# GLA and mLSTM heads: the products of a head's result issued by kind over its four tiles instead of tile by tile

## The edit

The four tiles' products, 16 in all, are issued by kind: first the two prompt products of every tile, then the four products of the samples, then the four folds. The products themselves, their operands, their banks, the waits ahead of them and the counting of `o_psum` are as before.

```diff
-            for f in range(4):
-                bk, c = B[4 + f], slice(f * P, (f + 1) * P)
-                mm(bk[:, 0:256], vrow[:, 0, c], att[:, 0:256], start=True, stop=False)
-                mm(bk[:, 128:256], vrow[:, 1, c], att[:, 256:384], start=False, stop=False)
-                mm(bk[:, S0:T], vs[96:128, c], att[96:128, 384:416], start=False, stop=False)
-                mm(bk[:, S0:T], state_rows(ml)[:, c], core.fold[:], start=False, stop=True).then_inc(s["o_psum"], 1)
+            cols = [slice(f * P, (f + 1) * P) for f in range(4)]
+            for f, c in enumerate(cols):
+                mm(B[4 + f][:, 0:256], vrow[:, 0, c], att[:, 0:256], start=True, stop=False)
+                mm(B[4 + f][:, 128:256], vrow[:, 1, c], att[:, 256:384], start=False, stop=False)
+            for f, c in enumerate(cols):
+                mm(B[4 + f][:, S0:T], vs[96:128, c], att[96:128, 384:416], start=False, stop=False)
+            for f, c in enumerate(cols):
+                mm(B[4 + f][:, S0:T], state_rows(ml)[:, c], core.fold[:], start=False, stop=True).then_inc(s["o_psum"], 1)
```

## What the kernel has to compute

```python
# GLA, one chunk
att = jnp.where(mask, att, 0.0)
o_intra = jnp.einsum('bhij,bjhv->bihv', att, vc)
o_inter = jnp.einsum('bihk,bhkv->bihv', qc * jnp.exp(b), s)
return s_new, o_inter + o_intra
# mLSTM, one chunk
num = jnp.einsum('bhij,bjhv->bihv', qk, vc) + w_inter * jnp.einsum('bihk,bhkv->bihv', qc, cm)
h = num / den
```

## Baseline

| | |
|---|---|
| median of 3 runs | 2157.36 us (2154.17 to 2159.16) |
| profiled execution, its span | 2154.4 us |
| TensorE busy (PE; weight loads PEld) | 2052.2 us, 95% (1922.2 us, 89%) |
| VectorE busy (DVE) | 1441.7 us, 67% |
| ScalarE busy (ACT) | 1013.7 us, 47% |
| HBM over the span | 202 GB/s |
| products of the result (L884): weight loads | 256 in all: 32 for each of 8 heads |

### Its profile

The page is one execution under the profiler, slowest core; times in us unless marked ns, Lnnn a source line. Parts: engine busy times, 40 slices in busy tenths (PEclk is TensorE's granted clock), DMA queues, the critical chain, the costliest instruction groups (busy, mean ns, idle before and its releaser), DMA issues. The chain is left out here.

```text
span 2154.4 us, 40601 instructions
## 1 busy us (share of the span) xinstructions
PE 2052.2 (95%) x14991; PEld 1922.2 (89%) x14991; DVE 1441.7 (67%) x2666; ACT 1013.7 (47%) x1541; POOL 281.6 (13%) x425
## 2 busy tenths in 40 slices
PE   5999999999999999999999699999999999989997
PEld 4898989998989999898999689989888888888997
DVE  7553747565649475685655668887888788885543
ACT  4444444443444344343243436557465564564444
POOL 1010202010101102020100021121211312201000
PEclk9899999999999999999999899999999999999998
DMA  5484858585947759496875376675665766666852
GB/s 151 138 273 122 277 150 305 153 292 152 294 121 229 227 168 291 127 310 210 294 250 189 95 210 185 181 213 172 212 194 173 214 188 202 204 219 199 275 185 84
DMA packets 337138, 437.65 MB, mean 203 GB/s; under 512 B 17624, under 2 KB 296664, under 8 KB 335532
## 3 DMA queue, kind: packets, MB, share of 16 engines
q1 hardware_dynamic: 298316, 297.67, 45.8%
q0 software_dynamic: 38448, 137.76, 18.9%
q10 hardware_dynamic: 224, 0.05, 0.0%
HBM read 355.35 MB, written 80.06 MB: 202 GB/s over the span
## 5 line engine op out<-in xcount | busy, mean ns | idle before, releaser
L145 PE MATMUL bank<-xn_hi,w_hi 128*128 128x288 f32 x3584 | 1079.0, 301 | 13.8 <-ACT ssd_z L2226 5.2
L146 PE MATMUL bank<-xn_lo,w_hi 128*128 128x288 f32 x3584 | 1060.2, 296 | 0.0
L147 PE MATMUL bank<-xn_hi,w_lo 128*128 128x288 f32 x3584 | 1057.8, 295 | 0.0
L132 DVE TENSOR_TENSOR w_lo<-w_raw,w_hi 128x1024 fp32r<-128x1024 f32 x512 | 623.8, 1224 | 583.7 <-ACT w_hi L126 574.4
L126 ACT ACTIVATE w_hi<-w_raw 128x1024 fp32r<-128x1024 f32 x512 | 540.6, 1059 | 898.7 <-PE bank L147 800.1
L145 PEld LDWEIGHTS bank<-xn_hi,w_hi 128*128 128x128 f32 x3584 | 675.7, 189 | 40.5 <-issue 20.5
L146 PEld LDWEIGHTS bank<-xn_lo,w_hi 128*128 128x128 f32 x3584 | 676.8, 189 | 6.0
L147 PEld LDWEIGHTS bank<-xn_hi,w_lo 128*128 128x128 f32 x3584 | 677.4, 189 | 0.0
L1303 DVE SCALAR_TENSOR_TENSOR state<-state,decay,bank 128x512 f32<-128x512 f32 x128 | 92.2, 742 | 0.0
L1976 POOL DMA_DIRECT2D out_ssm_s<-ssd_state x64 | 48.2, 759 | 297.1 <-DVE ssd_state L2414 235.9
L2248 ACT ACTIVATE ssd_state<-ssd_state,ssd_we 128x128 f32<-128x128 f32 x256 | 82.5, 414 | 0.0
(11 more groups left out here) (466 smaller groups left out, 2304.8 us busy)
## 6 DMA issues: line engine op xcount, KB each, us to landing
w_raw<-in_w_in_ab SPq DMA_DIRECT2D x224, 512.0 KB, 4.0
w_raw<-in_w_in_c SPq DMA_DIRECT2D x128, 512.0 KB, 4.3
w_raw<-in_w_out_ab SPq DMA_DIRECT2D x64, 512.0 KB, 4.6
w_raw<-in_w_out_c SPq DMA_DIRECT2D x64, 512.0 KB, 4.1
state<-in_state_gla POOLq DMA_DIRECT2D x32, 512.0 KB, 10.0
out_gla_s<-state POOLq DMA_DIRECT2D x32, 512.0 KB, 4.4
state<-in_state_mlstm_c POOLq DMA_DIRECT2D x32, 512.0 KB, 11.4
out_mc_s<-state POOLq DMA_DIRECT2D x32, 512.0 KB, 5.2
```

The lines of the kernel that those rows point to most:

```text
L132: dve.tensor_tensor(core.w_lo[:, j], core.w_raw[:, j % RAW], core.w_hi[:, j].bitcast(F32), ALU.subtract).then_inc(ws["split"], 1)
L145: pe.matmul(banks[m][:, 0:T], core.w_hi[:, j, kk, col], hi[:, k], start=f, stop=False)
L146: pe.matmul(banks[m][:, 0:T], core.w_hi[:, j, kk, col], lo[:, k], start=False, stop=False)
L147: ins = pe.matmul(banks[m][:, 0:T], core.w_lo[:, j, kk, col], hi[:, k], start=False, stop=e)
```

## Measured

The kernel needs nearly the same time, 0.29% less.

| | before | after |
|---|---|---|
| median | 2155.26 us (7 runs, 2154.17 to 2159.16) | 2150.52 us (7 runs, 2147.69 to 2152.42) |
| ratio | | 0.9971, 95% interval 0.9962 to 0.9981: 6.2 us less, between 4.1 and 8.2 (the two medians lie 4.7 us apart) |
| span of the profiled execution | 2154.4 us | 2149.2 us |

What follows compares the result with a forecast made beforehand. TensorE was taken to bound the kernel where the change acts. Six row changes saved at 0.11 us gave 0.66 us a head, 5.3 us over eight heads, for 2152.0 us, range 2148.0 to 2156.5.

Steps and rivals of the forecast that it cites:

- TensorE bounds this stretch: mLSTM heads: TensorE busy 297.08 of 300 us, so time taken out of its stream should come off the end.
- the change of rows is what costs: Before and behind the samples' product on 32 rows: each change of rows costs about 0.11 us; eight a head become two.
- the adding into the same columns: Rival: the extra 0.11 us is an accumulation wait; gain half or less, about 2155 us; within 0.2% had chance 0.36.
- The sum: Heads' result products: six changes saved at 0.11 us, 0.66 us a head, 5.3 us over eight heads.
- the prompt products also lose a restart behind a narrow one: Prompt products: losing their restart behind a narrow product could bring a little more than the sum; no size given.
- VectorE's bunched copies do no harm: Four mLSTM copies of 0.4 us, then 2.57 us idle before VectorE's next split; if splits are delayed, 2162 us, slower 0.04.

Runs made afterwards that it cites:

- three other kernels: Against the kernel before: old order, samples' product on 128 rows, 0.9953; prompt by kind, samples and fold by tile, 1.0019; changed order, samples' product on 128 rows, 0.9950.

## Looking back

### Why the prediction came near, and which term was mis-sized

The main cause: TensorE loses 0.20 us each time it goes from a wide product on 128 rows of its array to a product on 32 rows, and 0.11 us each time it comes back. Issuing the products by kind leaves one such pair in a head where there were four, so the head's result takes 4.81 us in place of 5.72, 7.3 us less over eight heads. What proves it is the kernel with the order untouched and only the samples' product widened to 128 rows with zeros: its head takes 4.50 us, less than the change left, and the kernel 0.9953 of the time before (0.9936 to 0.9969). With the widened product the order by kind takes the same 4.50 us, so the order had no worth of its own.

Point by point:

- That TensorE bounds this stretch, so that time taken out of its stream comes off the end: right. From one head's result to the next it takes 0.90 to 0.92 us less over the first seven heads, the last head's result ends 7.0 us earlier of the 7.3 saved, and the hand-over to the next layer starts 7.04 us earlier.
- That the change of rows is what costs, and not the adding into the same columns: right, by the kernel with 128 rows, which still adds into the same columns back to back and lost all of the cost. The Trainium skill says in "TensorEngine Tiling (Array Packing)", section Key Properties, that a change of tiling mode drains TensorE. The trace agrees in that each change costs time, 0.11 to 0.20 us; that the engine drains there no run shows by itself.
- The sum: six changes at 0.11 us, 0.66 us a head and 5.3 us in all. This term was mis-sized. 0.11 us was read from the step out of the 32 rows, between two narrow products, and put down for the step in as well. The step in stands behind a wide product and costs 0.20 us. The trace before shows that step too: 0.31 to 0.32 us from the last prompt load to the samples' load, where two narrow loads of 128 rows stand 0.11 us apart. With the samples' product on 128 rows the same step took 0.11 to 0.12 us. The true sum is 3 x (0.20 + 0.11), or 0.93 us a head; 0.91 was measured, 7.3 us in all.
- That the prompt products also lose a restart behind a narrow one: not seen. The next tile's first load followed the fold's second by 0.11 us before the change, the spacing within a pair.
- That VectorE's bunched copies do no harm: right. They run as one block of 1.55 us, and behind one more operation VectorE is idle for 2.18 us before its next split. The delay went to ScalarE, whose next split lost its 0.27 us of idle time and came 0.15 us later behind the result; TensorE did not wait for it.
- The time: 2152.0 us was forecast, 2150.52 measured, by the ratio 6.2 us less than before (4.1 to 8.2). This interval holds the forecast's 5.3 us as well as the stream's 7.3, so the time does not tell them apart; the weight loads do. In the two profiled executions 5.2 us is left. Ahead of the last head's result TensorE lost 1.6 us to waits for an incoming state and gained 1.3 us because its clock did not fall to half where it had before; in the hand-over one wait for weights took 16.22 us and not 14.68, and 0.3 us more went behind it. As that wait stood between 15.28 and 15.47 us in three other kernels, the 1.5 us is not shown to belong to the change. So it is luck that the forecast of 5.3 us stood 0.9 us from the measured 6.2, where its term was 2.0 us short. Its starting point, the median of the first three runs (2157.36 us), also lay 2.1 us above that of all seven (2155.26 us).

### What to carry to other kernels

Count how often a stream of short products changes the number of rows of the array that it uses. Price each change from the weight loads' starting times, separately for the way in and the way out and by what stands ahead. Group the products by rows, or, where the operands allow it, fill the missing rows with zeros: here that gave 0.47% against the 0.29% of the new order, as a load of 32 rows takes as long as one of 128 (0.18 and 0.19 us) and the product's columns are the same. The two intervals touch (0.9936 to 0.9969 and 0.9962 to 0.9981), but the loads of a head's result, 4.50 and 4.81 us, are apart. Read the clock behind any new run of narrow products before trusting the sum: with the prompt's products by kind, but the samples' product and the fold tile by tile, TensorE's stream grew shorter by 0.24 us a head, and yet the kernel took 1.0019 of the time before.

### What the runs showed of the hardware that was not expected

Going to 32 rows costs more behind a wide product (0.20 us behind one of 128 columns) than behind a narrow one (0.11 us behind one of 32 columns). Why is not shown. An estimate that would fit: in these traces passes of 256 columns space the loads by 0.22 us and passes of 128 columns by 0.11 to 0.12, so by columns a pass of 32 takes about 0.03 us. If the load behind a change waits until the pass ahead has ended, the wide pass costs some 0.08 us more than the narrow one, near the 0.09 us measured. No run varied the columns, and all products of the result on 32 rows used rows 96 to 127.

TensorE's clock can fall to half while the trace shows the engine busy throughout. With the samples' products and the folds alternating, 16 narrow passes with a change of rows at every second one, it fell to 0.50 in five of eight heads for some 3.4 us and cost 1.5 us each time. With the same 16 passes grouped by kind it stayed at 1.00 behind all eight results of the profiled execution, as it did tile by tile. What tells the two apart stays open.

The spread of the kernel before goes with its clock. Of its 13 runs in the rounds of the experiments the two shortest have spans of 2153.0 us at a mean granted clock of 0.988, the longest 2159.2 us at 0.983, and those between lie nearly in this order. One such fall, for some 3.4 us behind a wait of 2.92 us, stands in the profiled execution of this kernel. Where the others lie, and whether any is of the kind seen behind the narrow passes, no run shows, as only the profiled executions have the clock by stretch.
